# The first layer's output projection in three fp32r passes, with x1 handed on as plain fp32

**Trace summary.** The page is one execution under the profiler, slowest core; times in us unless marked ns, Lnnn a source line. Parts: engine busy times, 40 slices in busy tenths (PEclk is TensorE's granted clock), DMA queues, the critical chain, the costliest instruction groups (busy, mean ns, idle before and its releaser), DMA issues. The chain is left out here.

```text
span 2228.1 us, 49672 instructions; the slowest of 8 cores (2196.0 to 2228.1 us)
## 1 busy us (share of the span) xinstructions
PE 1823.5 (82%) x22061; PEld 1541.6 (69%) x22061; DVE 796.0 (36%) x1607; ACT 394.1 (18%) x831; POOL 729.2 (33%) x421
## 2 busy tenths in 40 slices
PE   4899999999999489999998990788849999783344
PEld 4799999999999378887887880344437777562221
DVE  3422221000000167787787762354420000052133
ACT  2100000000000134443434430112110000042110
POOL 3012222211231244544544423466434466200102
PEclk9999999999999699999999995799979999896677
DMA  7644443222221641232232104644232333347512
GB/s 177 182 143 139 142 140 115 88 84 73 85 84 44 137 79 39 54 74 59 54 74 58 25 13 129 210 169 172 61 126 79 111 124 112 103 99 176 180 40 78
DMA packets 125339, 230.04 MB, mean 103 GB/s; under 512 B 16229, under 2 KB 76868, under 8 KB 124790
## 3 DMA queue, kind: packets, MB, share of 16 engines
q1 hardware_dynamic: 106942, 159.89, 24.6%
q0 software_dynamic: 17488, 56.03, 9.8%
q10 hardware_dynamic: 696, 10.94, 1.8%
HBM read 162.36 MB, written 82.88 MB: 110 GB/s over the span
## 5 line engine op out<-in xcount | busy, mean ns | idle before, releaser
L207 PE MATMUL ei_ps<-ei_w_high,x_high 128*128 128x336 f32 (+4 forms) x1616 | 494.5, 306 | 40.2 <-DVEq L260 25.2
L207 PE MATMUL ei_ps<-ei_w_high,x_low 128*128 128x336 f32 (+4 forms) x1616 | 494.8, 306 | 0.0
L207 PE MATMUL ei_ps<-ei_w_low,x_high 128*128 128x336 f32 (+4 forms) x1616 | 494.2, 306 | 0.0
L207 PEld LDWEIGHTS ei_ps<-ei_w_high,x_high 128*128 128x128 f32 (+2 forms) x1616 | 297.3, 184 | 43.5 <-DVEq L260 25.2
L207 PEld LDWEIGHTS ei_ps<-ei_w_low,x_high 128*128 128x128 f32 (+2 forms) x1616 | 297.6, 184 | 1.8
L207 PEld LDWEIGHTS ei_ps<-ei_w_high,x_low 128*128 128x128 f32 (+2 forms) x1616 | 296.6, 184 | 1.8
L171 POOL TENSOR_TENSOR ei_w_high<-ei_w,ei_one 128x2688 fp32r<-128x2688 f32 (+1 forms) x13 | 54.2, 4166 | 517.1 <-PE ei_ps L207 504.9
L1225 PE MATMUL eo_b<-eo_w,eo_yT 128*128 128x512 f32 (+1 forms) x352 | 167.2, 636 | 9.0 <-ACT eo_yT L1340 9.0
L245 DVE COPY ei_stage<-ei_ps 128x256 f32<-128x256 f32 (+4 forms) x58 | 26.7, 460 | 345.6 <-PE ei_ps L207 345.6
L207 PE MATMUL oi_ps<-oi_w_high,x_high 128*128 128x512 f32 (+1 forms) x352 | 141.4, 402 | 6.0 <-POOL oi_w_low L174 6.0
L207 PE MATMUL oi_ps<-oi_w_high,x_low 128*128 128x512 f32 (+1 forms) x352 | 140.2, 398 | 0.0
(11 more groups left out here) (272 smaller groups left out, 3088.0 us busy)
## 6 DMA issues: line engine op xcount, KB each, us to landing
oi_w<-in_odd_w_in POOLq DMA_DIRECT2D x10, 2048.0 KB, 9.1
s_p<-ei_stage SPq DMA_DIRECT2D x120, 168.0 KB
eo_taps<-s_p SPq DMA_DIRECT2D x30, 512.0 KB, 8.6
em_rkv<-s_p SPq DMA_DIRECT2D x32, 384.0 KB, 5.2
em_rkv<-s_p_before POOLq DMA_DIRECT2D x32, 384.0 KB, 6.3
ei_w<-in_w_rec POOLq DMA_DIRECT2D x8, 1344.0 KB, 9.6
s_p<-oi_stage SPq DMA_DIRECT2D x42, 256.0 KB, 2.0
s_p_before<-ei_stage SPq DMA_DIRECT2D x60, 168.0 KB
```

The costliest lines, as they stand in the source:

```text
L207: mm = nc.tensor.matmul(ps[n % NB][0:rows, 0:cw], x[:, k, lo:lo + rows], y[:, b, k, 0:cw], start=(k == 0 and i == 0), stop=(k == KD - 1 an ...
```

**Starting point.**

| what | value |
|---|---|
| time, median of 3 runs | 2237.57 us (2223.25 to 2262.4) |
| the profiled execution: its time, its span | 2230.01 us, 2228.1 us |
| span of the eight cores | 2196.0 to 2228.1 us |
| TensorE busy | 1823.5 us (82%) |
| VectorE, ScalarE, GpSimd busy | 796.0, 394.1, 729.2 us |
| `eo` on TensorE, first turn of y to last turn of x1 | 1402.2 to 1625.7 us |
| the turns of y in it, first to last | 1402.2 to 1601.8 us |
| TensorE's wait for the weights ahead of the first turn | 62.9 us |
| `oi` on TensorE | 1647.1 to 1928.8 us |
| HBM read, written | 162.36 MB, 82.88 MB |

**Task.**

```python
u = c * h                                    # taps of the convolution
yB = b * sum(conv_w[j] * ucat[:, j:j + T] for j in range(CONV_W))
y = jnp.concatenate([yA * jax.nn.silu(zA), yB * jax.nn.silu(zB)], axis=-1) @ even_w_out   # 1024 -> 1024
x1 = layer_norm(alpha * x + y, ln_g[0], ln_b[0])
...
p = x1 @ odd_w_in                            # 1024 -> 5120, the layer behind
```

**Change tried.** A function `project_gated` takes the place of `project_out` for the first layer. It splits the weights slice by slice (ScalarE the high part, VectorE the low part, four raw slices in turn) and splits y behind the turn in the same way; multiplies in three fp32r passes; keeps two y parts, two `silu` and `u0` buffers and three residual buffers; turns the next tile's y between the two product halves of a tile; and writes the turned x1 as plain fp32 to a DRAM tensor. `project_in` of the second layer loads it back tile by tile and splits it there: four tiles ahead of the first weights, the others behind them. `project_out` keeps only what the last layer uses.

```diff
+def project_gated(nc, ph, ident, tiles, w, ln_g, ln_b, kept, x_tiles, x_few, conv_taps, u_stores):
+        w_high, w_low = sb("w_high", [P, KW, D], FP32R), sb("w_low", [P, KW, D], FP32R)
+        yT_high, yT_low = sb("yT_high", [P, SLOTS, KW, P], FP32R), sb("yT_low", [P, SLOTS, KW, P], FP32R)
...
+            load_y(0)
...
+            for k in range(W_SLOTS):
+                load_w(k)
+            load_y(1)
+            for t in range(RES):
+                load_x(sp, t)
+            for k in range(W_SLOTS, KW):
+                load_w(k)
...
+            for t in range(NT):
+                if t + 2 < NT:
+                    load_y(t + 2)
+                if t:
+                    store(t - 1)
...
+            def turn(t):
+                n = tiles[t]["n"]
+                pe.wait_ge(s["y_ready"], t + 1)
+                for j in range(2):
+                    if t:
+                        pe.wait_ge(s[f"yl{j}"], t)
+                for k in range(KW):
+                    m = tr(bank[k // 4][:, (k % 4) * P:(k % 4) * P + n], yin[0:n, k * P:(k + 1) * P], ident[0:n, 0:n])
+                m.then_inc(s["y_T"], 1)
+
+            def products(t, j):
...
+                for k in range(KW):
...
+                    if t == 0 and j == 0:
+                        pe.wait_ge(s["w_split"], k + 1)
+                    mm(out, yT_high[:, b, k, 0:n], w_high[:, k, cols], start=(k == 0), stop=False)
+                    mm(out, yT_high[:, b, k, 0:n], w_low[:, k, cols], start=False, stop=False)
+                for k in range(KW):
+                    if j == 0 and k % 4 == 0:
+                        pe.wait_ge(s[f"yl{k // 4}"], t + 1)
+                    m = mm(out, yT_low[:, b, k, 0:n], w_high[:, k, cols], start=False, stop=(k == KW - 1))
+                m.then_inc(s["products"], 1)
...
+            turn(0)
+            for t in range(NT):
+                products(t, 0)
+                if t + 1 < NT:
+                    turn(t + 1)
+                products(t, 1)
+                if t:
+                    transposes(t - 1)
+            transposes(NT - 1)
...
+        @block.vector
...
+            gate_taps(0)
+            for k in range(KW):
+                split_w(k)
+                if k == 1:
+                    gate_silu(0)
+            if NT > 1:
+                gate_taps(1)
+            low_y(0)
+            dve.wait_ge(s["params"], 16 * 2)
+            for t in range(NT):
+                if t + 1 < NT:
+                    gate_silu(t + 1)
+                    low_y(t + 1)
+                if t:
+                    norm_b(t - 1)
+                if t + 2 < NT:
+                    gate_taps(t + 2)
+                norm_a(t)
+            norm_b(NT - 1)
...
+        @block.scalar
...
+            for t in range(NT):
+                if t + 1 < NT:
+                    high_y(t + 1)
+                if t:
+                    turned_x(t - 1)
+                    if t + 2 >= RES and t + 2 < NT:
+                        load_x(act, t + 2)
+                if t + 2 < NT:
+                    gate_tanh(t + 2)
+            turned_x(NT - 1)
...
+        @block.gpsimd
...
+            conv(0)
+            for t in range(NT):
+                if t + 1 < NT:
+                    conv(t + 1)
+                if t:
+                    norm(t - 1)
+            norm(NT - 1)
```

`conv` (GpSimd: six convolution operations, then `ya * silu` and `tap * silu` into `yin`) is as in the kernel before, and so is the arithmetic of the norm. In `turned_x` ScalarE copies the turned tile out of PSUM and issues the store `act.dma_start(x_tiles[t, :, :, 0:n], xT[:, b, :, 0:n])`. In `project_in`:

```diff
         def copy_out(eng, copy, parity, out_sem, split, split_w, also=(), halves=None):
+            for t in split_order[0:4]:
+                split(t)
             if x_source is not None:
                 for t in range(SLOTS):
                     split(t)
             split_w()
+            for t in split_order[4:]:
+                split(t)
...
+            for i, t in enumerate(split_order):
+                if i >= SLOTS:
+                    sp.wait_ge(s["x_split"], i - SLOTS + 1)
+                sp.dma_start(x_in[:, i % SLOTS, :, 0:x_rows(t)], x_tiles[t, :, :, 0:x_rows(t)]).then_inc(s[f"x_loaded{i % SLOTS}"], 16)
```

More of the change, by code:

```diff
@@ L94, in _, with project_in @@
                         sp.sem_clear(sem)
-def project_in(nc, ph, x_high, x_low, chunks, kept, x_source=None, ident=None, pad_rows=(), few=None, beside=(), mix=None):
+def project_in(nc, ph, x_high, x_low, chunks, kept, x_source=None, ident=None, pad_rows=(), few=None, beside=(), mix=None, x_tiles=None):
     NB, BESIDE = 6, 6
@@ L126, in project_in @@
         stage = ctx.enter_context(nc.sbuf_tensor(f"{ph}_stage", [P, NB, CW], FP32))
-        if x_source is not None:
+        if x_source is not None or x_tiles is not None:
             x_in = ctx.enter_context(nc.sbuf_tensor(f"{ph}_x_in", [P, SLOTS, KD, P], FP32))
@@ L134, in project_in @@
         block = ctx.enter_context(nc.Block())
+        first_x = [tile[0] // P for tile in chunks[0][1] if tile[0] is not None] if x_tiles is not None else []
+        split_order = first_x + [t for t in range(X_TILES) if t not in first_x] if x_tiles is not None else []
         def split_tile(t):
+            if x_tiles is not None:
+                cols = slice(t * P, t * P + x_rows(t))
+                return x_in[:, split_order.index(t) % SLOTS, :, 0:x_rows(t)], x_high[:, :, cols], x_low[:, :, cols]
             lo, rows, _ = chunks[0][1][t]
@@ L193, in _ @@
                     pe.wait_ge(s["x_split"], n + 1)
+                if x_tiles is not None and lo is not None:
+                    pe.wait_ge(s["x_split"], split_order.index(lo // P) + 1)
                 if n >= NB:
@@ L250, in low_part @@
                 x, high, low = split_tile(t)
-                dve.wait_ge(s["x_high"], t + 1)
+                dve.wait_ge(s["x_high"], (split_order.index(t) if split_order else t) + 1)
                 nc.vector.tensor_tensor(low, x, high.bitcast(FP32), ALU.subtract).then_inc(s["x_split"], 1)
@@ L282, in high_part @@
                 x, high, _ = split_tile(t)
-                act.wait_ge(s[f"x_loaded{t % SLOTS}"], 16 * (t // SLOTS + 1))
+                i = split_order.index(t) if split_order else t
+                act.wait_ge(s[f"x_loaded{i % SLOTS}"], 16 * (i // SLOTS + 1))
                 nc.scalar.copy(high, x).then_inc(s["x_high"], 1)
@@ L1096, in _ @@
                      (turn, t + 1, "k"), (turn, t + 1, "r"), (products, t + 1, 0), (products, t + 1, 1)])
-def project_out(nc, ph, ident, tiles, width, w, ln_g, ln_b, kept, xT=None, gate=None, w_in=None):
+def project_gated(nc, ph, ident, tiles, w, ln_g, ln_b, kept, x_tiles, x_few, conv_taps, u_stores):
+    width = 2 * AW
     KW = width // P
@@ L1111, in project_out @@
+def project_out(nc, ph, ident, tiles, width, ln_g, ln_b, kept, w_in):
+    KW = width // P
+    HALF = D // 2
+    NT = len(tiles)
     with ExitStack() as ctx:
@@ L1113, in sb @@
             return ctx.enter_context(nc.sbuf_tensor(f"{ph}_{name}", shape, FP32))
-        ws = w_in if w_in is not None else sb("w", [P, KW, D])
         g_b, b_b = sb("g", [P, D]), sb("b", [P, D])
@@ L1121, in project_out @@
         rstd, half = sb("rstd", [P, 1]), sb("half", [P, 1])
[L1122 to L1126, removed]
         bank = [ctx.enter_context(nc.psum_tensor(f"{ph}_b{i}", [P, 512], FP32)) for i in range(8)]
-        s = Sems(nc, ctx, ph, "w params conv_w half y_loaded0 y_loaded1 x_loaded0 x_loaded1 y_ready y_T yT0 yT1 products res var rstd scaled "
-                              "normed x_T x_high x_split dve pool tanh taps_read silu gated act", kept)
+        s = Sems(nc, ctx, ph, "params half y_loaded0 y_loaded1 x_loaded0 x_loaded1 y_T yT0 yT1 products res var rstd scaled normed dve", kept)
         block = ctx.enter_context(nc.Block())
@@ L1138, in counts @@
             return out
-        y_in, x_in, x_out = counts(LOADED), counts(("x",)), counts(("out",))
-        u_stores = gate["u_out"] if gate else {}
+        y_in, x_in, x_out = counts(("y",)), counts(("x",)), counts(("out",))
         @block.sync
         def _(sp):
[L1144 to L1147, removed]
             def load_y(t):
-                if gate and t >= SLOTS:
-                    sp.wait_ge(s["gated"], t - SLOTS + 1)
-                if not gate and t:
+                if t:
                     sp.wait_ge(s["y_T"], t)
-                for kind in LOADED:
-                    for lo, n, src in tiles[t][kind]:
-                        sp.dma_start(into[kind](t % SLOTS)[lo:lo + n, :], src).then_inc(s[f"y_loaded{t % SLOTS}"], 16)
+                for lo, n, src in tiles[t]["y"]:
+                    sp.dma_start(yin[lo:lo + n, :], src).then_inc(s[f"y_loaded{t % SLOTS}"], 16)
             def load_x(t):
@@ L1161, in load_x @@
                     sp.wait_ge(s["normed"], t - SLOTS + 1)
-                    if xT is not None:
-                        sp.wait_ge(s["x_T"], t - SLOTS + 1)
                     if x_out[t - SLOTS]:
@@ L1175, in _ @@
             load_y(0)
-            if gate:
-                cw = gate["conv_w"].rearrange("(o j) n -> o (j n)", o=1)
```

(75 more changed lines are left out.)

211 lines of the change are left out of this document (210 added, 1 removed).

**Estimate beforehand.** A loop through turn, y's low part, norm, taps and GpSimd's gating, not TensorE, was to bound the first projection. Savings of 6 and 6 us against costs of 3 and 5 gave about -4: 2228 us, range 2198 to 2252.

**Outcome.** Change in run time: +0.76%.

| what | before | changed |
|---|---|---|
| median of 7 runs each | 2229.78 us (2223.25 to 2262.4) | 2260.83 us (2241.45 to 2339.43) |
| ratio to before, 95% interval | 1 | 1.0076 (1.0045 to 1.0107) |
| profiled execution: time, span | 2230.01, 2228.1 us | 2248.26, 2246.5 us |
| granted clock, by core | 0.918 to 0.925 | 0.908 to 0.914 |
| TensorE, VectorE busy | 1823.5, 796.0 us | 1799.4, 843.3 us |

The changed kernel is slower by 0.8%, about 17 us. The ratio leaves out executions in which the cores of one die ran at a lower clock, and four of the seven of the changed kernel are such ones, which is why its plain median stands higher than the ratio; the other three took 2241.45 to 2250.36 us.

The account below looks back on a forecast made before the run.

Parts of the forecast that it names:

- within 2%: Whole kernel: changed time within 2% of before, chance 0.91; faster by over 2% 0.06, slower by over 2% 0.03.
- the sign: Whole kernel: the terms sum to about -4 us, so slightly faster than before.
- the handover of x1: Start of the second layer's projection: four x1 tiles split ahead of its first weights cost 5 us more.
- TensorE is idle there anyway: x1's reload, 5.5 MB each way, falls where next layer's first weights load and TensorE is busy 4.1 us of 30.
- its slow case: Loop stretches to 22 us under port contention, reload holds next layer 20 us: about 2280 us; over 2% slower 0.03.
- most of TensorE's saving would not arrive: First layer's projection: 48 us saved over eleven tiles if TensorE set the pace; most expected not to arrive.
- a loop of turn, low part of y, half a norm, taps, gating, next turn: First layer's projection: this chain sets about 19.2 us a tile, saving 0.6 us ten times, 6 us.
- allowed for semaphores: First projection's loop: its links sum to 18.7 us a tile, with semaphores about 19.2.
- The 2 us for the turn: First projection's loop: turning y on TensorE takes 2 us of each tile's chain.
- TensorE's own saving per tile: First projection: fp32 products 15.0 us a tile, three fp32r passes about 10.5 us, so 4.4 us saved.
- The 6 us from an earlier second turn: First projection's start: weights arriving in slices let tile 0's products start during loading, second turn earlier, about 6 us saved.
- the tail: First projection's end: two fp32r halves between the last turn and the last norm cost 3 us.

**Why the prediction was wrong.**

Measured: 1.0076 of before, some 17 us slower, and a median of 2260.83 us, above the range of 2198 to 2252. Three of its seven executions, 2241.45 to 2250.36 us, lie inside that range, near its upper end. Forecast: 2228 us, about 4 us faster, and within 2% at 0.91. "Within 2%" held; the sign and the median's place in the range did not.

**The main cause of the loss** is the handover of x1 to the second projection. From the last turn of x1 to the first product behind it TensorE stood 19.7 us before and 38.45 us after (medians over the cores): +18.8 us. The prediction put 5 us on it, for four tiles split ahead of the weights, and nothing for the store and the reload, on the ground that TensorE is idle there anyway. That is the step that failed, a term three to four times too small. A reload of 20 us stood in the prediction only as part of its slow case, together with a stretched loop. With x1 sent through DRAM alone, and the old fp32 products, the same stretch took 37.7 us and the kernel 1.0056 of before (1.001 to 1.0103), so the longer handover belongs to the DRAM path and not to the three passes. By the traces of one core each it has three parts: the last store has to land before the next stage may begin (+3.6 us); the weights' split stands in ScalarE's queue behind four tiles, which come in pairs through two buffers while 4 MB of weights load (+9.1 us); and VectorE's low part of the weights ran beside GpSimd's split of the second chunk of the weights and took 11.18 us in place of 4.49 (+6.7 us). TensorE was indeed idle in this stretch, but it was waiting for a chain of work, and what is added ahead of the end of a wait is paid in full.

**The last part is contention between VectorE and GpSimd.** Of VectorE's two subtractions of 128x2048, the first took 8.97 us beside a GpSimd operation of 7.01 us that had begun 0.2 us earlier, the second 2.28 us. With GpSimd held back until the first chunk was split, VectorE's part took 4.50 us again and TensorE started 6.7 us earlier. The Trainium skill, "SBUF — State Buffer", section "Who interferes with whom", says that a VectorE instruction with two SBUF inputs contends with a GpSimd instruction that reads SBUF, and that the port pair they share is an exclusive lock; the 8.97 us, about the GpSimd operation and then one subtraction, agree. The kernel won nothing clear by it, 1.009 of before, as the low parts of x1 met the same GpSimd work 5 us later (20.3 us for four of 1.23 us). With the weights split ahead of all x1 tiles the start came 13.2 us earlier and the second projection took 19.7 us longer, 1.0132 of before. In every order tried, subtractions that fell into GpSimd's 17 us of work on the second chunk of weights were held up, and neither of the two orders repaired the handover. The first two parts (the store's landing and the queue) are read from the traces; that the queue held up the first product is also shown by these 13.2 us.

**That most of TensorE's saving would not arrive was right**, and for the reason given: a loop of turn, low part of y, half a norm, taps, gating, next turn. Forecast 19.2 us a tile, seen 19.3 on the profiled cores ((1601.41 - 1427.39)/9; before (1601.39 - 1424.80)/9 = 19.6). That it fits so closely is in part luck: in the tile whose turn began at 1504.01 us, GpSimd's gating took 12.4 us and not 11.4, two of its operations lasting 2.2 us in place of 1.26, and this took up what had been allowed for semaphores. The 2 us for the turn held because TensorE, after its wait, was granted the lower clock (0.50) there; at the higher one a turn took 1.09 us. Two GpSimd operations more made each tile 2.5 us longer; a third of the products less left the turns 19.4 us apart; and the same operations in another order, with tile t+2's taps ahead of the low part and the norm's second half and its silu and tanh one step earlier, brought the turns to 14.9 us and the kernel to 0.9924 of before (0.9903 to 0.9945). So the order of two queues costs 1.5% of the kernel, twice the measured loss. TensorE's own saving per tile, forecast at 4.4 us, is about 2.9: full-speed fp32 tiles of before took 13.97 us for 32 passes, and fp32r passes at full clock follow one another by 0.23 us (starts at 1510.16, 1510.39 and 1510.62), 48 of them 11.0 us.

**The 6 us from an earlier second turn did not come.** It stands 57.8 us behind the stage's start (1427.39 - 1369.60), before 58.3 (1424.80 - 1366.52). The first turn is earlier, but the last four weight slices were requested only at 1390.4 us, once slots came free, and landed from 1407 us on, and VectorE makes tile 1's taps behind their split.

**What the forecast did not see either** is what the change takes off VectorE. In the kernel before, x1's low part (1.2 us) stood between the norm and the taps. With it gone and nothing else of the projection changed, the turns came 1.07 us closer, 11 us in all. The changed kernel puts y's low part into the same place, and so gives this back. In the terms of the forecast's sum: the loop and the earlier second turn -12 us forecast, -2.5 measured; the tail, from the last turn of y to the last turn of x1, +3 and +1.7; the handover +5 and +18.8.

**What to carry to other kernels.**

Before pricing a faster engine, walk once round the loop that ends at its next start, across all in-order queues, and add it up; if the loop is longer than the engine's own work, first move what belongs to the next tile (here taps and silu) ahead of what waits for this one. A buffer sent through DRAM at a stage boundary is priced by the chain to the first product, with store, loads, buffer slots and splits in their queue order, not by bytes or by the idle share of TensorE. Where VectorE and GpSimd both read SBUF with long instructions, an order that frees one VectorE instruction can just move the collision to the next, as it did in both orders tried here.

**What the runs showed of the hardware.**

A VectorE subtraction of 128x2048 with both inputs in SBUF took 2.28 us alone. Begun 0.2 us behind a GpSimd operation of 7.01 us it took 8.97 us, and the one right behind it 2.28 us again. Subtractions of 128x1024 took 1.23 us alone; of three beside two GpSimd operations of 7.90 and 9.82 us, two were held, and the three took 18.85 us together. So in these runs each long GpSimd operation held one VectorE instruction until it ended, and the length of GpSimd's instruction, not VectorE's, set the price.

A wait of TensorE can cost more than its length. In the kernel before, a tile's 32 passes took 13.97 us (start 1485.29) and, behind a turn that had waited 3.5 us for GpSimd, 16.59 us (start 1505.83), of which the first 4.7 us were at a granted clock of 0.50:

```profile
1485.29 13.97 PE L1225 MATMUL eo_b<-eo_w,eo_yT 128*128 128x512 f32 x32 [0.87 <-ACT eo_yT L1340]
...
1503.65 1.42 PE L1217 MATMUL eo_b<-ident,eo_yin 128*128 128x128 f32 x8 [3.52 <-POOLq L1393]
...
1505.83 16.59 PE L1225 MATMUL eo_b<-eo_w,eo_yT 128*128 128x512 f32 x32 [0.77 <-ACT eo_yT L1340]
```

```profile
1505.83:1510.50 4.67, 4.67 (x6) 2.09 (x7) 4.63 (x7) 2.36 (x3) 0.86 (x1) 0.50 0.92 316
```
